# Side products of the delta stage: 20 parts a round in place of 32, and three tiles in the last chunk's round

## What was changed

The table of places is no longer the same for all rounds. Counted in parts, the rounds take:

| round | -1 | 0 | 1 | 2 | 3 | 4 | 5 | 6 | 7 | 8 | 9 |
|---|---|---|---|---|---|---|---|---|---|---|---|
| before | 32 gate | 32 gate | 32 gate | 32 memory | 32 | 32 | 32 | 8 | 0 | 0 | 0 |
| after | 32 gate | 32 gate | 24 gate | 8 gate, 12 memory | 20 | 20 | 20 | 20 | 20 | 0 | 24 |

(The first memory parts of round 2 are those of the sum of squares.) The 24 parts of round 9 are the last three memory tiles; they are summed in a bank of the inverse, which has no use in that round. The weights of the late stage that take over the ring's slots are loaded in two groups, three tiles in round 8 and three in round 9, each as its slot comes free.

```diff
-    PLACES = [2, 4, 0, 2, 4, 4, 0, 4, 4, 4, 0, 4]
+    FULL, LIGHT, CHAIN = [2, 4, 0, 2, 4, 4, 0, 4, 4, 4, 0, 4], [0, 2, 0, 2, 2, 4, 0, 4, 2, 2, 0, 2], [0, 6, 0, 6, 0, 6, 0, 3, 0, 3, 0, 0]
+    PLACES = {-1: FULL, 0: FULL, 1: LIGHT[:-1] + [6]} | dict.fromkeys(range(2, 8), LIGHT) | {9: CHAIN}
+    LATE_ROUND = 9
...
-        for r in range(-1, HALO_TILE + 1):
-            for place, n in enumerate(self.PLACES):
-                n += self.EXTRA.get(r, 0)
+        for r in sorted(self.PLACES):
+            if r == self.LATE_ROUND:
+                self.early = parts[count][0]
+                assert parts[count][1] == 0
+            for place, n in enumerate(self.PLACES[r]):
                 self.parts_at[r, place] = parts[count:count + n]
                 count += n
...
+    def last_in(self, slot):
+
+        return max(u for j, u in enumerate(self.weights) if j % self.SLOTS == slot) + 1
 
     def out(self, u):
+        if u >= self.early:
+            return self.late_bank[:, 0:NMEM]
         return self.bank[:, 0:NO if self.units[u][0] == "gate" else NMEM]
...
-        aside = Aside(st, env, io, OUT)
+        aside = Aside(st, env, io, OUT, INV[:, 0])
...
+                    for i, (src, kt) in sorted(enumerate(late_units(io)[2][:WEIGHTS_EARLY]), key=lambda x: aside.last_in(x[0])):
+                        if r == (HALO_TILE + 1 if aside.last_in(i) <= aside.early else aside.LATE_ROUND):
+                            eng.wait_ge(S("aside_done"), aside.last_in(i))
+                            eng.dma_start(env["weights"][i][:, 0:kt], src).then_inc(S(f"late_weights_in{i}"), 16)
                     if r == HALO_TILE + 1:
-
-                        eng.wait_ge(S("aside_done"), len(aside.units))
-                        for i, (src, kt) in enumerate(late_units(io)[2][:WEIGHTS_EARLY]):
-                            eng.dma_start(env["weights"][i][:, 0:kt], src).then_inc(S(f"late_weights_in{i}"), 16)
...
                     if b == HALO_TILE:
-                        pe.wait_ge(S("aside_emptied"), len(aside.units))
+                        pe.wait_ge(S("aside_emptied"), aside.early)
```

More of the change, by code:

```diff
@@ L1039, with __init__ @@
 class Aside:
-    PLACES = [2, 4, 0, 2, 4, 4, 0, 4, 4, 4, 0, 4]
-    def __init__(self, st, env, io, bank):
-        self.st, self.env, self.io, self.bank = st, env, io, bank
+    FULL, LIGHT, CHAIN = [2, 4, 0, 2, 4, 4, 0, 4, 4, 4, 0, 4], [0, 2, 0, 2, 2, 4, 0, 4, 2, 2, 0, 2], [0, 6, 0, 6, 0, 6, 0, 3, 0, 3, 0, 0]
+    PLACES = {-1: FULL, 0: FULL, 1: LIGHT[:-1] + [6]} | dict.fromkeys(range(2, 8), LIGHT) | {9: CHAIN}
+    LATE_ROUND = 9
+    def __init__(self, st, env, io, bank, late_bank):
+        self.st, self.env, self.io, self.bank, self.late_bank = st, env, io, bank, late_bank
         self.units = [("gate", f) for f in range(Z_N - Z_G)] + [("sums", 0)] + [("mem", i) for i in range(2 * KD)]
@@ L1062, in __init__ @@
         self.squares = env["kv"][:, 0:KD]
-    EXTRA = {-1: 0}
+    def last_in(self, slot):
+        return max(u for j, u in enumerate(self.weights) if j % self.SLOTS == slot) + 1
     def out(self, u):
+        if u >= self.early:
+            return self.late_bank[:, 0:NMEM]
         return self.bank[:, 0:NO if self.units[u][0] == "gate" else NMEM]
@@ L1089, in load_after @@
     def load_after(self, pool, r):
-        for place in range(len(self.PLACES)):
+        for place in range(12):
             for u in self.ended(r, place):
```

## What the kernel has to compute

```python
xn = rmsnorm(x, norm_mix[l])
lru_x, lru_y, swa_p, rw, gl = jnp.split(xn @ w_in[l], IN_SPLITS, axis=-1)
...
def step(S, inp):                       # rwkv_scan, one token
    r_t, w_t, k_t, v_t, a_t, b_t = inp
    Sa = jnp.einsum('bhvk,bhk->bhv', S, a_t)
    S = S * w_t[:, :, None, :] + Sa[..., None] * b_t[:, :, None, :] + v_t[..., None] * k_t[:, :, None, :]
    return S, jnp.einsum('bhvk,bhk->bhv', S, r_t)
...
gates = jax.nn.sigmoid(gl.reshape(Bx, T, N_BRANCH, D_MODEL) + b_gate[l])
merged = sum(gates[:, :, n] * (o @ w_branch[l, n]) for n, o in enumerate((oA, oB, oC)))
x = x + merged @ w_out[l]
...
k, v = jnp.split(rmsnorm(mem, g) @ w_mem_kv, 2, axis=-1)   # mem_kv
```

## Baseline

| what | us |
|---|---|
| median of 3 runs (1007.67 to 1013.80) | 1008.59 |
| time of the profiled execution | 1005.54 |
| span of its slowest core, core 4 | 1003.9 |
| spans of cores 0 to 3 | 980.6 to 987.5 |
| TensorE busy, core 4 | 885.8 (88%) |
| VectorE busy | 465.2 (46%) |
| ScalarE busy | 310.7 (31%) |
| GpSimd busy | 154.6 (15%) |
| mean granted TensorE clock, core 4 | 0.870 of full speed |

### Profiler output for the unedited kernel

One profiled execution on the slowest core, in us unless ns is written; L12 is line 12 of the kernel. 1 busy time (PEld: TensorE's weight loads), 2 busy tenths in 40 slices (PEclk: granted clock), 3 DMA queues, 4 the chain that ended last, 5 costly groups with the idle time before them and its releaser, 6 DMA issues. The chain is left out here.

```text
span 1003.9 us, 24712 instructions; the slowest of 8 cores (980.6 to 1003.9 us)
## 1 busy us (share of the span) xinstructions
PE 885.8 (88%) x9179; PEld 813.7 (81%) x9179; DVE 465.2 (46%) x1085; ACT 310.7 (31%) x670; POOL 154.6 (15%) x325
## 2 busy tenths in 40 slices
PE   5989999898258979999999987787699899999996
PEld 4888989787248869788888876676699699999996
DVE  3576457674302445565566556633231213555401
ACT  5515043434031252433424433223502213222101
POOL 0110101000202241413404403200000001222100
PEclk9998999999759989899999977986688868888888
DMA  8333624310365324231220040000599326667640
GB/s 263 133 121 93 184 56 127 69 41 28 103 191 186 113 86 141 65 90 47 68 86 5 24 151 3 2 3 2 174 332 345 107 71 206 218 221 212 207 128 28
DMA packets 61795, 118.75 MB, mean 118 GB/s; under 512 B 16288, under 2 KB 37344, under 8 KB 61168
## 3 DMA queue, kind: packets, MB, share of 16 engines
q1 hardware_dynamic: 55488, 94.06, 30.8%
q0 software_dynamic: 5760, 20.97, 6.5%
q10 hardware_dynamic: 432, 2.14, 0.7%
HBM read 107.17 MB, written 10.10 MB: 117 GB/s over the span
## 5 line engine op out<-in xcount | busy, mean ns | idle before, releaser
L224 PE MATMUL inproj_dense<-x_hi,win_win_hi 128*128 128x384 f32 (+1 forms) x328 | 107.8, 338 | 11.4 <-DVE x_lo L689 11.4
L224 PE MATMUL inproj_dense<-x_lo,win_win_hi 128*128 128x384 f32 (+1 forms) x328 | 104.6, 329 | 0.0
L2522 PE MATMUL late_dense<-late_x_scaled,late_weights 128*128 128x146 f32 x544 | 81.9, 321 | 0.0
L2522 PEld LDWEIGHTS late_dense<-late_x_scaled,late_weights 128*128 128x128 f32 x544 | 81.2, 221 | 0.0
L1145 PE MATMUL delta_attended<-delta_x_scaled,weights 128*128 128x146 f32 x384 | 62.8, 319 | 13.8 <-ACT delta_x_scaled L1102 8.2
L224 PEld LDWEIGHTS inproj_dense<-x_hi,win_win_hi 128*128 128x128 f32 x328 | 64.8, 197 | 12.5 <-issue 12.0
L1698 ACT COPY delta_off_times_inverse<-delta_inverse 128x256 f32<-128x256 f32 (+1 forms) x86 | 30.9, 361 | 132.8 <-PE delta_inverse L1969 130.9
L1658 POOL TENSOR_TENSOR delta_off_blocks<-delta_gram,delta_squares 128x512 f32<-128x512 f32 (+1 forms) x43 | 57.9, 1363 | 81.7 <-ACT delta_gram L1693 81.7
L1145 PEld LDWEIGHTS delta_attended<-delta_x_scaled,weights 128*128 128x128 f32 x384 | 56.3, 211 | 17.4 <-issue 16.3
L224 PE MATMUL inproj_dense<-x_hi,win_win_lo 128*128 128x384 f32 (+1 forms) x328 | 66.6, 325 | 0.0
L224 PEld LDWEIGHTS inproj_dense<-x_lo,win_win_hi 128*128 128x128 f32 x328 | 64.6, 197 | 0.1
(11 more groups left out here) (314 smaller groups left out, 1623.2 us busy)
## 6 DMA issues: line engine op xcount, KB each, us to landing
late_weights<-in_w_up SPq DMA_DIRECT2D x26, 512.0 KB, 4.7
weights<-in_w_in POOLq DMA_DIRECT2D x24, 512.0 KB, 5.2
weights<-in_w_up SPq DMA_DIRECT2D x18, 512.0 KB, 4.7
weights<-in_w_mem_kv POOLq DMA_DIRECT2D x16, 512.0 KB, 4.6
win_win_raw<-in_w_in SPq DMA_DIRECT2D x15, 512.0 KB, 5.0
inproj_whole<-in_w_in SPq DMA_DIRECT2D x13, 512.0 KB, 7.2
scratch_z<-inproj_mixed SPq DMA_DIRECT2D x9, 520.0 KB, 3.2
delta_k_v<-scratch_z SPq DMA_DIRECT2D x16, 256.0 KB, 4.4
```

Source lines behind the costliest of these rows:

```text
L224: mm = pe.matmul(self.bank(u, banks), w[w_no % 2][:, k, :], x[:, k, col:col + n], start=(i == 0), stop=(i == len(products) - 1), skip_grou ...
L2522: mm_ = lambda *a, **k: pe.matmul(*a, skip_group_check=True, **k)
```

## Expected

TensorE bounds full rounds, small steps and a lower clock the light ones. Savings of 2.0, 2.3, 5.2, 1.2 and 2.0 us against +5.0 gave -7.7 us, 1008.6 to about 1001 us, range 992 to 1010 (8 in 10).

## On the chip

Run time went up by 1.7%.

The kernel became slower: 1030.57 us, median of 6 runs (1026.41 to 1032.71), where the kernel before took 1009.1 us on the same chip (6 runs, 1004.76 to 1013.8). The ratio is 1.0174, with a 95% interval of 1.0135 to 1.0212. The profiled execution took 1028.89 us, and its slowest core, core 6, spans 1027.3 us.

What follows compares the result with a forecast made beforehand.

Steps and rivals of the forecast that it cites:

- The size of a part: TensorE's side products in the delta stage: a memory part costs 0.215 us, a gate part of two matmuls 0.25 us.
- rounds 3 to 5 give back 5.2 us, round 1 2.0 and round 2 2.3: Delta stage, TensorE-bound rounds: fewer parts save 2.0 us in round 1, 2.3 in round 2, 5.2 together in rounds 3 to 5.
- the two light rounds, 6 and 7, get shorter with fillers (-1.2 and -2.0 us): Delta stage rounds 6 and 7: 12 and 20 added parts keep the clock up, saving 1.2 and 2.0 us.
- The cost of 24 parts in the last chunk's chain, +5 us: Last chunk's round: 24 parts at clock 0.54 are 9.6 us of TensorE; pauses hide about half, so +5 us.
- The way to the slower side: Delta stage: 20 parts leave TensorE too idle, clock about 0.87, kernel 1014 us; slower by over 1% had chance 0.12.

## Review

### Why the prediction was wrong

- **The main cause, which the prediction left out.** The new table of places lets units of the side products end in the middle of a place. In rounds 1 to 7 all units use one memory bank, so TensorE stops there until VectorE, which first has other work in its order, has emptied it. TensorE waited 19.5 us for that in rounds 1 to 7 of the slowest core, where it waited 0.7 us before. With two parts of a round moved so that units end with a place again, and as many parts as in the change, rounds 1 to 7 took 280.1 us in place of 301.8; with such an end put into each of rounds 2 to 5 of the old kernel they took 305.5 us in place of 288.3. The wait was in the diff: running sums of 10 and 14 parts with units of 8, against 8, 16, 24 and 32. The prediction priced parts by their number alone and put the wait for the bank at nothing, without a reason.
- **The size of a part.** The prediction took 0.215 us for the part of a memory tile and 0.25 us for a gate's, by dividing a timeline row by its count. But 16 tiles of 8 matmuls are 128 matmuls, and the page before counts 256: the trace lists each of these matmuls twice. A part costs 0.43 us, a gate's about 0.5 us. So 12 parts taken from a round are 5.2 us of TensorE's work, not 2.6. The saving seen was still small: without the waits at unit ends, rounds 3 and 4 took 36.1 and 37.0 us in place of 39.0, since smaller waits (0.8 us for ScalarE's decay rates, where two parts had stood) and, in round 4, a clock of 0.95 take the rest.
- **The forecast that rounds 3 to 5 give back 5.2 us, round 1 2.0 and round 2 2.3.** They changed by +0.1, +1.7 and -1.4 us, and rounds 1 and 2 by +4.6 and +1.6 us. In round 1 the parts taken away had stood before a wait for ScalarE, which grew from 4.0 to 6.0 us, three unit ends within places added 2.9 us of waiting, and the clock was 0.84 where it had been 0.96 on the same core.
- **The forecast that the two light rounds, 6 and 7, get shorter with fillers (-1.2 and -2.0 us).** They grew by 3.4 and 2.8 us. Without the waits at unit ends they took 38.1 and 42.3 us against 38.7 and 42.6: the room was there. They took in 12 and 20 parts, 5.2 and 8.6 us of work, at no cost. The forecast gain of 1.2 and 2.0 us came to 0.6 and 0.3 us even so. This step was right in its mechanism and missed for the main cause.
- **The cost of 24 parts in the last chunk's chain, +5 us: 9.6 us of work, half of it hidden in the chain's pauses.** The tail grew by 7.7 us, and by 8.7 us with these parts put into the old kernel alone. The work was put too low and the hiding didn't come. In that kernel the parts kept TensorE busy for 13.65 us on core 6, and on balance nothing was hidden: TensorE's idle time in the tail grew, from 23.1 to 24.9 us. What gave time back was the clock, 0.83 in place of 0.73, at which TensorE's other work there took 36.4 us in place of 42.6. The prediction had no such gain, and that its +5 came as near to 7.7 as it did is luck.
- **The way to the slower side** was a clock that falls because 20 parts are too few. It came in part. On the slowest core the clock fell in rounds 1 to 4 (to 0.84, 0.92, 0.96 and 0.92), and in rounds 6 and 7 it rose, from 0.87 and 0.84 to 0.92. With 20 parts and units that end with a place it still fell to 0.88, 0.95 and 0.91 in rounds 2, 4 and 5 of the same core, in round 5 after a wait of 1.05 us at a place that the new table leaves empty. Round 5 took about 3 us more than round 3 at full clock, but that isn't the loss: rounds 1 to 7 of that kernel together were shorter than before (280.1 against 288.3 us). Whether the fewer parts or the empty place lowers the clock stays open.

The sum as measured: +13.5 us in rounds 1 to 7 and +7.7 us in the tail, 21.2 us, beside the 21.5 us between the medians and the 17.6 us that the ratio of 1.0174 gives. Without the unit ends within places in rounds 1 to 7 the change is about level with the kernel before (ratio 1.0065, 1.0019 to 1.0111): what the rounds gain, 8 to 10 us, the chain of the last tile takes back.

### What to carry to other kernels

When filler work is cut into parts and laid between the steps of another pipeline, look first at where its own units end: a unit's last part should be the last before a step of the pipeline, so that the engine that empties its buffer has that step's time to do it. Then count: moving fillers off a full round gained less than their time here, and putting them into a serial chain cost all of it, apart from what a higher clock gave back. Before a row's time is divided by its count, hold the count against the program's own number of operations.

### What the runs showed of the hardware

Each of these f32 matmuls stands in the trace as two instructions: six parts of a memory tile are x12 in the row, and 128 matmuls x256 on the page. TensorE's granted clock stayed at 1.00 through a stop of 2.98 us and stood at 0.56 and 0.50 in the 6 us after it, so that a short stop can cost again after it has ended. The length of the stop alone doesn't tell: after one of 1.05 us, with units that end at place ends, the clock was 0.58, 0.50 and 0.78 in three slices of 3 us, and a round with a stop of 2.4 us kept 1.00. In the old kernel with one such stop a round, 2.4 us of waiting cost 2.9 us in two rounds at clock 1.00 and 4.4 us in one at 0.96. Work laid into the last tile's chain raised the clock of that stretch from 0.70 to 0.83 (medians of the cores), so that TensorE's other work there became quicker.
